# Cast packets of 512 elements, casts of the feed-forward weights issued earlier, positions loaded once

## The diff under test

The DMAs that cast view a row of 2048 elements as four runs of 512 with the run outermost, where before four groups of whole rows were the outer dimension. Ten casts of feed-forward weights (w_up0 and w_down0) are merged into the first input projections, ahead of all other work of GpSimd in slot 0; the casts at later places stay, and so all behind these ten come earlier in the list by ten. The positions of all eight tiles come in one DMA, and each of the eight tables has buffers of its own (laid over the feed-forward weight buffers), so that ScalarE doesn't wait for a store; the first `up` load waits for all stores.

```diff
--- before.py
+++ after.py
@@ -189,7 +189,7 @@
             plan = (r_plan if light[0] == "r" else a_plan)(light[1], light[2])
         if k == 0:
             rope = [("ropecalc", s, t) for s in range(NSEQ) for t in range(NT)]
-            plan[-1] = merge(plan[-1], rope)
+            plan[-1] = merge(merge(plan[-1], rope), [("cast", 1)] * 10)
 
         lead = list(plan[-1])
         if ffn:
@@ -334,18 +334,24 @@
     Kf = [[buf(f"Kf{s}{p}", [T], BF16) for p in range(2)] for s in range(NSEQ)]
     Vsb = [[buf(f"V{s}{p}", [NB, 128], BF16) for p in range(2)] for s in range(NSEQ)]
 
+    at = place["at"]
     wup_s = [buf(f"wup{i}", [KD, 2, 128], BF16) for i in range(3)]
     wd_s = [buf(f"wd{i}", [NPAIR, 128], BF16) for i in range(2)]
+    f_at = place["at"]
+    place["at"] = at
+    Cst = [buf(f"Cst{i}", [T], BF16) for i in range(NSEQ * NT)]
+    Sst = [buf(f"Sst{i}", [T], F32) for i in range(NSEQ * NT)]
+    assert place["at"] <= f_at
+    place["at"] = f_at
+    ang = buf("ang", [T], F32)
+    zz = buf("zz", [T], F32)
+    zf = buf("zf", [T], F32)
+    place["at"] = f_at
     f_xn = buf("fxn", [KD, T], BF16)
     f_rstd = buf("frstd", [T], F32)
     at = place["at"]
     f_sq = buf("fsq", [KD, T], BF16)
-    posi = buf("posi", [T], I32)
-    ang = buf("ang", [T], F32)
-    zz = buf("zz", [T], F32)
-    zf = buf("zf", [T], F32)
-    Cst = [buf(f"Cst{i}", [T], BF16) for i in range(2)]
-    Sst = [buf(f"Sst{i}", [T], F32) for i in range(2)]
+    posi = buf("posi", [NSEQ * NT, T], I32)
     assert place["at"] <= at + NPAIR * T * 2
     place["at"] = at
     actb = buf("actb", [NPAIR, T], BF16)
@@ -906,9 +912,7 @@
                 _, s, t = u
                 n = nth[u]
                 table("trig_and_small")
-                if n >= 2:
-                    act.wait_ge(rope_out[n % 2], 32 * (n // 2))
-                for i, dst in enumerate((Sst[n % 2], Cst[n % 2])):
+                for i, dst in enumerate((Sst[n], Cst[n])):
                     act.wait_ge(rope_step, 12 * n + 7 + 5 * i)
                     act.activation(out=dst, in_=zz, func=AF.Sin, bias=CNPI, scale=TWO_PI).then_inc(sin_full)
             elif kind == "proj":
@@ -1086,10 +1090,10 @@
             elif kind == "ropecalc":
                 _, s, t = u
                 n_r = nth[u]
-                dve.wait_ge(posi_in, 16 * (n_r + 1))
+                dve.wait_ge(posi_in, 16)
                 if n_r:
                     dve.wait_ge(sin_full, 2 * n_r)
-                dve.tensor_copy(out=ang, in_=posi).then_inc(rope_step)
+                dve.tensor_copy(out=ang, in_=posi[:, n_r, :]).then_inc(rope_step)
                 n_rope += 1
                 dve.wait_ge(rope_step, n_rope)
                 dve.tensor_scalar(out=ang, in0=ang, scalar1=invf[:, 0:1], scalar2=None, op0=ALU.mult,
@@ -1103,10 +1107,10 @@
                                       op1=ALU.add).then_inc(rope_step)
                     n_rope += 1
                     dve.wait_ge(rope_step, n_rope)
-                    dve.tensor_copy(out=posi, in_=zz).then_inc(rope_step)
+                    dve.tensor_copy(out=posi[:, n_r, :], in_=zz).then_inc(rope_step)
                     n_rope += 1
                     dve.wait_ge(rope_step, n_rope)
-                    dve.tensor_copy(out=zf, in_=posi).then_inc(rope_step)
+                    dve.tensor_copy(out=zf, in_=posi[:, n_r, :]).then_inc(rope_step)
                     n_rope += 1
                     dve.wait_ge(rope_step, n_rope)
                     dve.tensor_tensor(out=zz, in0=zz, in1=zf, op=ALU.subtract).then_inc(rope_step)
@@ -1153,8 +1157,8 @@
     def gpsimd_program(pool):
         def cast(n, i):
             r, rr = pieces(n)[i]
-            dst = wb[n].rearrange("(r c) -> r c", c=2048)[r:r + rr, :].rearrange("(a b) c -> b a c", b=4)
-            src = wf[n][r:r + rr, :].rearrange("(a b) c -> b a c", b=4)
+            dst = wb[n].rearrange("(r c) -> r c", c=2048)[r:r + rr, :].rearrange("r (b c) -> b r c", b=4)
+            src = wf[n][r:r + rr, :].rearrange("r (b c) -> b r c", b=4)
             pool.dma_start(out=dst, in_=src).then_inc(cast_done[(n, i)], 16)
 
         pool.dma_start(out=cmat, in_=cmat_d.rearrange("p (a b) -> p a b", a=3)).then_inc(cmat_in, 16)
@@ -1235,9 +1239,6 @@
                                        op=ALU.add).then_inc(halo_full)
             elif kind == "gelu":
                 _, s, l, t, cs = u
-                if nth[u] == 0:
-                    for i in range(2):
-                        pool.wait_ge(rope_out[i], 32 * (NSEQ * NT // 2))
                 for c in cs:
                     up = ("up", s, l, t, c)
                     acc = agv[nth[up] % 4]
@@ -1267,6 +1268,8 @@
                          (ffnc, ffnc_d.rearrange("p (a b c) -> p a b c", a=2, b=48)), (qkg, qkg_d), (invf, invf_d),
                          (sk[0:1, :], sinks_d)):
             sp.dma_start(out=dst, in_=src).then_inc(const_in, 16)
+        sp.dma_start(out=posi.rearrange("p a b -> p (a b)"),
+                     in_=pos_d.rearrange("s t -> (s t)").unsqueeze(0).broadcast_to([128, NSEQ * S])).then_inc(posi_in, 16)
         cast_seen = {}
 
         def weight(n, first, cols):
@@ -1299,6 +1302,8 @@
                 n = nth[u]
                 if n == 0:
                     rope_store(sp, NSEQ * NT - 1)
+                    for i in range(2):
+                        sp.wait_ge(rope_out[i], 32 * (NSEQ * NT // 2))
                 if n >= 3:
                     b, nn = bank_of[up_order[n - 3] + (1,)]
                     sp.wait_ge(bank_full[b], nn)
@@ -1316,17 +1321,11 @@
                 _, s, t = u
                 n = nth[u]
                 if n > 0:
-                    sp.wait_ge(rope_step, 12 * n)
-                sp.dma_start(out=posi, in_=pos_d[s:s + 1, t * T:(t + 1) * T].broadcast_to([128, T])).then_inc(posi_in, 16)
-                if n > 0:
                     rope_store(sp, n - 1)
             elif kind == "rope":
                 _, s, t = u
                 n = nth[u]
-                if n == 0:
-                    for i in range(2):
-                        sp.wait_ge(rope_out[i], 32 * (NSEQ * NT // 2))
-                else:
+                if n > 0:
                     last = before("rot", u)
                     sp.wait_ge(rot_full, nth[last] + 1)
                 sp.dma_start(out=Ct, in_=cos_d[ropes(s, t)]).then_inc(rope_in, 16)
@@ -1336,8 +1335,8 @@
 
     def rope_store(sp, n):
         sp.wait_ge(sin_full, 2 * n + 2)
-        sp.dma_start(out=sin_d[n], in_=Sst[n % 2]).then_inc(rope_out[n % 2], 16)
-        sp.dma_start(out=cos_d[n], in_=Cst[n % 2]).then_inc(rope_out[n % 2], 16)
+        sp.dma_start(out=sin_d[n], in_=Sst[n]).then_inc(rope_out[n % 2], 16)
+        sp.dma_start(out=cos_d[n], in_=Cst[n]).then_inc(rope_out[n % 2], 16)
 
     up_order = [u for u in order if u[0] == "up"]
     down_order = [u for u in order if u[0] == "down"]
```

## The computation

```python
def reference(x, ...):                       # x (16, 2048, 1024) f32, positions (16, 2048) int32
    h = x
    for layer in range(2):
        if layer == 0:                       # Griffin block, width 1344
            h = h + recurrent_block(rms_norm(h, a_norm[0]), a_w_gate[0], a_w_in[0], ..., a_w_out[0])
        else:                                # 16 query heads, 2 kv heads, window 128, sinks
            h = h + swa_layer(rms_norm(h, b_norm[0]), k_sh, v_sh, positions, b_w_q[0], ...)
        h = h + conv_ffn(rms_norm(h, f_norm[layer]), f_w_up[layer], ..., f_w_down[layer])
        if layer == 0:
            k_sh, v_sh = shared_kv(h, kv_norm, w_k, w_v, k_norm, positions)
    return h

def recurrent_block(hn, w_gate, w_in, conv_w, conv_b, w_rg, b_rg, w_ig, b_ig, lam, w_out):
    gate = jax.nn.gelu(hn @ w_gate)
    xr = causal_depthwise_conv(hn @ w_in, conv_w, conv_b)       # width 4
    y = rg_lru(xr, w_rg, b_rg, w_ig, b_ig, lam)                 # scan over time
    return (gate * y) @ w_out

def conv_ffn(hn, w_up, conv_w, conv_b, w_down):                 # 1024 -> 2 x 3072 -> 1024
    up = causal_depthwise_conv(hn @ w_up, conv_w, conv_b)       # width 3
    gate, val = jnp.split(up, 2, axis=-1)
    return (jax.nn.gelu(gate) * val) @ w_down

def rope_partial(x, positions):                                 # first 16 of 64 dims
    ang = positions.astype(jnp.float32)[..., None] * inv_freq
    cos, sin = jnp.cos(ang)[:, :, None, :], jnp.sin(ang)[:, :, None, :]
    ...
```

## Baseline

| what | value |
|---|---|
| median of 3 runs | 4209.2 us |
| the profiled execution, its own time | 4197.23 us |
| its span, slowest core | 4195.7 us (cores: 4173.5 to 4195.7) |
| busy in the span | PE 82%, DVE 51%, ACT 49%, POOL 26% |
| page, first slices of DMA (tenths, 40 slices of 105 us) | 9 7 6 8 5 5 4 2 3 4 ... |
| the same of PE | 1 2 5 6 9 6 7 8 9 8 ... |
| granted TensorE clock, 80 to 250 us, and 850 to 1050 us | 0.58, 0.94 |
| PE busy of 170 us, and DMA share, 80 to 250 us | 50.83 us, 0.75 |
| DMA share, 250 to 450 us, and 450 to 650 us | 0.90, 0.81 |
| SyncE issues the loads of the positions at | 4.25, 66.72, 98.54, 123.13, 145.60, 171.70, 194.19, 206.51 us |
| GpSimd issues the casts at | 9 first and 2 of w_up0 from 20.44 to 30.53 us, the next at 252.78 us, the last three at 570.99 us |
| cast queue over the span | 52832 packets, 53.67 MB, 9.6% of 16 engines |

### Profiler output for the unedited kernel

How to read it: one execution, slowest core, us unless ns; L and a number is a source line. 1 busy time by engine, 2 the same in 40 slices (tenths; PEclk the granted TensorE clock), 3 DMA queues, 4 the chain that set the end, 5 groups by cost and what they waited for, 6 DMA issues and landing times.

```text
span 4195.7 us, 55526 instructions; the slowest of 8 cores (4173.5 to 4195.7 us)
## 1 busy us (share of the span) xinstructions
PE 3454.0 (82%) x15640; PEld 1492.4 (36%) x15640; DVE 2121.2 (51%) x3224; ACT 2060.7 (49%) x3466; POOL 1078.1 (26%) x1412
## 2 busy tenths in 40 slices
PE   1256967898898988898898898898899899888899
PEld 0022323333333434333343434333344434333344
DVE  2444624546274564536366463636356374635444
ACT  1152723636365472646456273655547364564633
POOL 1050420312224051322316052231305133131312
PEclk6577988899999999999899999999899999899899
DMA  9769685542343433232343433223243443223244
GB/s 129 123 125 152 166 165 132 149 134 91 129 138 137 140 128 124 89 127 83 110 149 115 163 128 135 86 101 107 101 146 134 143 143 128 94 91 120 81 141 146
DMA packets 210663, 526.85 MB, mean 126 GB/s; under 512 B 57682, under 2 KB 67282, under 8 KB 210370
## 3 DMA queue, kind: packets, MB, share of 16 engines
q1 hardware_dynamic: 148322, 436.08, 31.7%
q0 software_dynamic: 52832, 53.67, 9.6%
q10 hardware_dynamic: 9216, 33.56, 2.2%
HBM read 556.66 MB, written 73.33 MB: 150 GB/s over the span
## 4 chain that ended last, share of the span: by engine, by line
PE 57%; ACT 13%; DMA 10%; DVE 9%; issue 7%; POOL 2%; ACTq 1%; SPq 0%; DVEq 0%; POOLq 0%
PE psum L635 25%; PE psum L646 13%; ACT L740 5%; PE psum L603 3%; DMA lw<-w_in_b 3%; PE psum L611 3%; PE psum L660 2%; PE psum L622 2%; DMA wd<-w_down_b 2%; ACT agv L904 2%; PE psum L731 2%; DVE acc L1034 2%; DVE lxn L981 2%; DMA wup<-w_up_b 1%; ACT agv L887 1%
## 5 line engine op out<-in xcount | busy, mean ns | idle before, releaser
L635 PE MATMUL psum<-fxn,wup 128*128 128x512 bf16 x6144 | 1518.9, 406 | 108.0 <-DVE agv L1083 80.0
L635 PEld LDWEIGHTS psum<-fxn,wup 128*128 128x128 bf16 x6144 | 624.7, 103 | 980.0 <-issue 380.8
L1076 DVE SCALAR_TENSOR_TENSOR agv<-psum,ffnc,agv 128x511 f32<-128x511 f32 x768 | 539.2, 743 | 653.6 <-ACT tails_f L893 653.6
L887 ACT ACTIVATE agv<-psum,ffnc 128x512 f32<-128x512 f32 x768 | 580.8, 774 | 559.6 <-PE psum L635 559.6
L646 PE MATMUL psum<-actb,wd 128*128 128x512 bf16 x3072 | 705.2, 388 | 74.0 <-DMA wd<-w_down_b 34.8
L1249 POOL TENSOR_TENSOR actb<-agv 128x512 bf16<-128x512 f32 x384 | 487.9, 1284 | 712.7 <-ACT agv L904 708.9
L1083 DVE SCALAR_TENSOR_TENSOR agv<-psum,ffnc,agv 128x510 f32<-128x510 f32 x768 | 535.5, 739 | 0.0
L977 DVE TENSOR_TENSOR h<-psum,h 128x512 f32<-128x512 f32 x256 | 176.4, 690 | 686.0 <-PE psum L646 513.1
L1234 POOL TENSOR_TENSOR agv<-agv,hal 128x4 f32<-128x4 f32 x288 | 58.2, 202 | 1776.6 <-DVE agv L1076 1776.4
L646 PEld LDWEIGHTS psum<-actb,wd 128*128 128x128 bf16 x3072 | 300.0, 99 | 473.2 <-issue 144.9
L595 PE MATMUL psum<-lxn,lw 128*128 128x512 bf16 x704 | 197.1, 430 | 193.1 <-DMA lw<-w_in_b 177.7
(11 more groups left out here) (112 smaller groups left out, 3356.3 us busy)
## 6 DMA issues: line engine op xcount, KB each, us to landing
wup<-w_up_b SPq DMA_DIRECT2D x384, 512.0 KB, 3.6
wd<-w_down_b SPq DMA_DIRECT2D x128, 768.0 KB, 5.1
w_up_b<-w_up POOLq DMA_DIRECT2D x12, 2048.0 KB, 92.3
lw<-w_in_b SPq DMA_DIRECT2D x88, 256.0 KB, 3.2
lw<-w_gate_b SPq DMA_DIRECT2D x88, 256.0 KB, 3.9
lw<-w_out_b SPq DMA_DIRECT2D x64, 352.0 KB, 6.1
xin<-x ACTq DMA_DIRECT2D x32, 512.0 KB, 7.9
lw<-w_q_b SPq DMA_DIRECT2D x64, 256.0 KB, 3.7
```

What stands on the lines that cost most here:

```text
L635: i = pe.matmul(bk, w[:, k, g, :], f_xn[:, k, :], start=k == 0, stop=k == KD - 1)
L887: act.activation(out=acc[:, g, :], in_=ps[b], func=AF.Identity, bias=ffnc[:, l, ch, 3:4], scale=ffnc[:, l, ch, 2:3]).then_inc(facc_full)
L1076: dve.scalar_tensor_tensor(out=acc[:, g, 1:T], in0=ps[b][:, 0:T - 1], scalar=ffnc[:, l, g * NPAIR + c, 1:2], in1=acc[:, g, 1:T], op0=ALU.mult,
```

## On the chip

The edit cost 10.5% of the run time.

The changed kernel took 4700.65 us, the median of 6 runs (4646.02 to 5035.78). The kernel before, run again beside it, took 4208.01 us; the ratio is 1.1049, with a 95% interval of 1.1033 to 1.1066. It is 10.5% slower.

The account below looks back on a forecast made before the run. It took late-landing transfers, not TensorE, to bound the first 600 us or so; 65 to 115 us from slot 0 and slot 1's start, perhaps 10 to 20 more, made about 100 off 4209.2: 4110 us, range 4050 to 4185.

Parts of the forecast that it names:

- the rate of the casts should hardly change: Early span, weight casts: with quarter packets their rate stays about the same, the first cast still needing about its 45.79 us.
- the way to the other side: Cast queue's ring fills, GpSimd stands at the issue, recurrence products come late, small packets cost more: about 4300 us; slower 0.07.
- Loads take a third or half as long, if the engines take turns by packets.: Start of feed-forward and second tile's w_in: quarter packets cut load waits to a third or half, giving 40 to 60 us.
- the 14 to 19 us of a cycle: Input projections: without the position wait, load, projection, conv and table take 14 to 19 us instead of about 24.
- One load of the positions saves 25 to 55 us.: Input projections: one position load instead of eight shortens the cycle five or six times, 25 to 55 us saved.
- Ten casts fill idle DMA time.: 80 to 250 us, busy share 0.75: ten casts move about 40 us of work from beside the first up tiles.
- the ring of descriptors: Cast queue: four times the descriptors fill its ring and GpSimd stands at the issue; the slower case, about 4300 us.

## Looking back

### Why the prediction was wrong

**The main cause: GpSimd stands at the issue of each cast until the one in front has landed, and the recurrence behind it stands too.** The new view of the casts keeps 4 as the outermost dimension and has four times the packets (209312 beside 52832). The changed kernel issued w_up casts about 46 us apart, each when the one before had landed, and GpSimd came to its first recurrence product at 513.72 us, where it had been 239.8 us. ScalarE waited 307.2 us for that product, and TensorE 315.1 us behind it. The first feed-forward matmul began 450.2 us later (840.7 us beside 390.5 us), the span was 448.8 us longer, and the rest of the kernel took as long as before. Four runs hold it up: the new packet view alone cost 7.6% (6.1% by the fastest core); the whole change with the old packet view cost 1.7%; the new packets with 16 as the outermost dimension cost 1.4%; the new packets with each cast cut in two cost 3.5%, against 10.5% for the change.

**Why the casts were also slow, not only late.** With one cast under way the cast queue was 31.1% busy as a share of the 16 engines (300 to 330 us, 52 GB/s), with two half casts 61.8%; before, with several side by side, 99.3% (107 GB/s of bf16 written by 1.50 MB in 14 us). So here only casts side by side filled the engines. (The shares count overlapping packets, since some go over 1, so 31.1% is no exact count of engines.) How a cast is laid over the engines, and what the outermost dimension of its view has to do with it, no run shows.

**The step that failed.** The prediction said that the rate of the casts should hardly change, and its sum put their issue at nothing. Row by row that was nearly right: the packets of all casts took 432 us on each engine beside 403 us. But the rate of a stream of casts was set by how many were under way together. One at a time, each w_up cast took 46.0 us, at 52 GB/s written instead of 107, and the last of the ten early casts left GpSimd at 509.86 us. The prediction named just this as the way to the other side (GpSimd stands at the issue, its products come late), sized it at about 4300 us, 90 us of loss where 448.8 us were measured, and gave slower 0.07. It could have been weighed from the trace before: 52832 packets for 13040 rows are four a row, and the first eleven casts, 3696 rows and by that an estimated 14784 packets, had gone out within 10.1 us (20.44 to 30.53 us) without a gap. With four times the packets the same rows are an estimated 59136. Whether so many would fit the trace before couldn't show, since no cast had stood at its issue there; unknown, that deserved far more than 0.07. And the ten casts moved ahead of all of GpSimd's arithmetic added to it: the new packets alone cost 7.6%, the whole change 10.5%.

**"Loads take a third or half as long, if the engines take turns by packets."** This came out for the loads, though packet size alone isn't the reason, and it was worth nothing. In the changed kernel a w_in load of slot 0 fell from 26.9 to 9.5 us in the median (80 to 200 us), and the first eight input projections began within 102.4 us instead of 135.0, 14.6 us each, inside the 14 to 19 us of a cycle that the prediction had put down to the positions alone. Fewer casts were under way (8.14 MB written in that stretch, 10.08 before), but with each cast cut in two 9.59 MB were written and a w_in load took 10.9 us. With packets of 512 and 16 as the outermost dimension it took 21.9 us, and with the ten early casts in rows of 2048 24.4 us. So here the view of the casts mattered more than the size of their data packets; how, no run shows. The 40 to 60 us of this term were not gained, because the recurrence then waited for GpSimd.

**"One load of the positions saves 25 to 55 us."** With the casts as before, the one load and the kept tables changed the time by +0.42% (+0.20 to +0.64). The cycle was sized wrong: the prediction took 24 us from the gaps between issues, for five or six cycles, and only the first four were so long (24.7 us each; 20.3 us without the position loads). All seven took 135.0 us, 19.3 us each, and without the position loads 123.0 us, 17.6 us each, still waiting on w_in tiles. The 12.0 us were gone at the first feed-forward matmul. The last of them went in a wait that the change itself brings and the prediction left out: the first `up` load waited 24.4 us for the last table's store, went out 19.3 us later than before, and TensorE waited 13.63 us for its tile instead of 4.08 us.

**"Ten casts fill idle DMA time."** The sign was wrong. With the old packets the ten early casts took the ratio from 1.0042 to 1.0172. The idle time was about 42 us of all 16 engines (a quarter of 170 us), but the ten casts are 4608 rows, and at the 0.61 us of a row that the prediction itself read they are an estimated 176 us of all 16 engines. They filled the engines (share 1.02 in 80 to 250 us, 0.75 before) and the loads queued: the eighth input projection began at 228.73 us instead of 205.00 us, TensorE then waited 35.2 and 29.2 us for w_ri and w_gate tiles instead of 8.9 and 4.2 us (0 to 650 us), and the first feed-forward matmul began at 467.3 us instead of 391.0 us, 76.3 us later. The span was 66.2 us longer; the other 10 us came back behind it.

**What stays open.** That GpSimd stands at issues is shown, up to 59.55 us in the changed kernel; what it counts there isn't. With rows of 2048 and the ten early casts, the first eleven casts, an estimated 14784 packets (3696 rows at 4), went out in one row and the next 2048 (512 rows) waited; with half pieces an estimated 12288 (768 rows at 16) went out and the next 4480 (280 rows) waited. Both fit a limit somewhere between 14784 and 16768 packets. But in the steady part only two halves of 256 rows, 8192 packets, were under way, and once GpSimd stood 47.39 us ahead of a half of 256, until 210.82 us, when the cast queue had all but run dry (1.00 MB written in 185 to 205 us, 0.03 MB in 205 to 215 us). A plain count of packets doesn't explain that. Nor do the runs show the ring of descriptors that the prediction speaks of. That the tiny packets take room as the others do is my reading of their number, and wasn't tried by itself; what is shown is that the casts of the change lose far less with a quarter of the packets (1.4% and not 10.5%), or in smaller DMAs (3.5%).

### What to carry to other kernels

An issuing engine that also computes isn't free of its DMAs (GpSimd stood 43.10 to 52.03 us ahead of each of the first six w_up casts): count the packets that it will have waiting (four times as many here), not the bytes, and put no arithmetic that others need behind a long row of issues. A cast whose view had 4 outermost kept the 16 DMA engines only 31.1% busy by itself here, so the rate depended on how many casts ran side by side (a w_up piece every 46 us one at a time, every 25 us as two halves together); the new view with 4 outermost took that away, and with 16 outermost the share in 250 to 450 us was 1.02 and not 0.37. Idle time of a shared resource beside a chain of dependent loads wasn't free room here: filling it made the loads of the chain wait (35.2 and 29.2 us for w_ri and w_gate tiles instead of 8.9 and 4.2). And when buffers are laid over others, the wait that this needs is a cost (the first `up` load went out 19.3 us later): price it with the rest.

### What the runs showed of the hardware that I had not expected

- In the changed kernel GpSimd's issue of a cast held it for up to 59.55 us (ahead of a w_up cast at 851.73 us) with no semaphore in play; the profile shows it only as idle time "issue".
- With packets of 512 the packets of a row took longer where the engines were full. One cast under way, 4 outermost: 1524 packets of 1 KB written, 31.1% of 16 engines over 30 us, are 0.098 us each, 0.39 us for a row. The 16 engines full with casts (98.2%, 2671 packets, 300 to 330 us, view with 16 outermost): 0.18 us each, 0.71 us for a row. Whole rows of 2048 at 99.3% took 0.61 us.
- Beside casts that wrote 9.59 and 10.08 MB in the same 120 us, a 256 KB load landed in 10.9 us (packets of 512, 4 outermost, half pieces) and in 26.9 us (rows of 2048, 4 outermost).
- GpSimd stood at issues even where no packets were cut: with rows of 2048 and the ten early casts, GpSimd stood 36.06 us ahead of its third w_up cast and 57.30 us ahead of its first w_down cast.
